# A mixture-of-experts layer on one core: gate turning, down biases and the norm weights' spread move from expert pair 14 to pair 10

**Profiler page.** One profiled execution on the slowest core, in us unless ns is written; L12 is line 12 of the kernel. 1 busy time (PEld: TensorE's weight loads), 2 busy tenths in 40 slices (PEclk: granted clock), 3 DMA queues, 4 the chain that ended last, 5 costly groups with the idle time before them and its releaser, 6 DMA issues.

```text
span 1046.8 us, 12083 instructions
## 1 busy us (share of the span) xinstructions
PE 975.9 (93%) x4950; PEld 423.7 (40%) x4950; DVE 253.1 (24%) x498; ACT 106.7 (10%) x166; POOL 16.1 (2%) x25
## 2 busy tenths in 40 slices
PE   9999999999999898897989898997989898999987
PEld 8675534343434242433334242434324242434322
DVE  2564442222222122212112122212112112213111
ACT  2332310001000000001000100001000100001002
POOL 1000010100000000000000000000000000000000
PEclk9999999999999999999999999999999999999999
DMA  9972799999999999999999999999999999999996
GB/s 315 403 318 95 275 378 422 410 423 428 428 429 429 426 429 428 431 427 428 428 430 428 428 430 428 430 428 428 429 430 428 428 430 428 430 422 423 421 419 232
DMA packets 47374, 421.20 MB, mean 402 GB/s; under 512 B 7409, under 2 KB 10353, under 8 KB 19826
## 3 DMA queue, kind: packets, MB, share of 16 engines
q1 hardware_dynamic: 41104, 413.94, 94.4%
q10 hardware_dynamic: 6242, 6.85, 2.1%
HBM read 419.73 MB, written 1.05 MB: 402 GB/s over the span
## 4 chain that ended last, share of the span: by engine, by line
PE 65%; DMA 32%; ACT 1%; issue 1%; DVE 1%; SPq 0%; POOL 0%; DVEq 0%; ACTq 0%; POOLq 0%
PE bank L629 64%; DMA ring<-in_w_up 29%; DMA ring<-in_w_down 2%; ACT work L587 1%; PE bank L1015 1%; DMA x<-in_x 0%; SPq L321 0%; DVE work L1098 0%; PE bank L1003 0%; DVE work L1426 0%; ACT work L471 0%; PE bank L775 0%; PE bank L643 0%; ACT work L621 0%; ACT work L614 0%
## 5 line engine op out<-in xcount | busy, mean ns | idle before, releaser
L629 PE MATMUL bank<-ring,work 128*64 128x512 f32 (+1 forms) x3208 | 748.6, 602 | 59.8 <-DMA ring<-in_w_up 41.7
L629 PEld LDWEIGHTS bank<-ring,work 128*64 128x64 f32 (+1 forms) x3208 | 257.7, 141 | 517.5 <-issue 516.9
L629 PE MATMUL bank<-work 128*32 128x32 f32 (+4 forms) x624 | 75.4, 299 | 2.1 <-POOL work L433 1.8
L1379 DVE TENSOR_SCALAR work<-bank 128x512 f32<-128x512 f32 x32 | 22.1, 692 | 209.7 <-PE bank L629 209.7
L1415 DVE COPY work<-bank 128x512 f32<-128x512 f32 x15 | 10.4, 691 | 237.6 <-PE bank L629 237.6
L629 PEld LDWEIGHTS bank<-work,hn 128*128 128x128 f32 x512 | 58.6, 192 | 12.2 <-issue 12.2
L629 PE MATMUL bank<-work,hn 128*128 128x128 f32 x512 | 61.9, 279 | 0.0
L629 PEld LDWEIGHTS bank<-work 128*32 128x32 f32 (+3 forms) x624 | 37.3, 139 | 43.3 <-issue 40.8
L1402 DVE TENSOR_SCALAR work<-bank 128x512 f32<-128x512 f32 x32 | 22.1, 692 | 94.7 <-PE bank L629 94.6
L1421 DVE TENSOR_TENSOR x<-bank,x 128x512 f32<-128x512 f32 x60 | 41.5, 692 | 11.1 <-PE bank L629 11.0
L629 PE MATMUL bank<-work,ring 128*128 128x256 f32 x192 | 42.2, 380 | 0.0
(11 more groups left out here) (150 smaller groups left out, 247.6 us busy)
## 6 DMA issues: line engine op xcount, KB each, us to landing
ring<-in_w_gate SPq DMA_DIRECT2D x56, 2048.0 KB, 26.9
ring<-in_w_up SPq DMA_DIRECT2D x52, 2048.0 KB, 26.4
ring<-in_w_down SPq DMA_DIRECT2D x50, 2048.0 KB, 26.9
ring<-in_w_up SPq DMA_DIRECT2D x22, 1024.0 KB, 26.8
ring<-in_w_down SPq DMA_DIRECT2D x20, 1024.0 KB, 8.7
ring<-in_w_gate SPq DMA_DIRECT2D x15, 1024.0 KB, 26.9
ring<-in_w_in SPq DMA_DIRECT2D x4, 2048.0 KB, 21.3
ring<-in_w_out SPq DMA_DIRECT2D x2, 2048.0 KB, 21.3
```

Source lines behind the costliest of these rows:

```text
L629: return pe.matmul(o, l, r, start=first, stop=last)
L1379: dve.tensor_scalar(by_row(gt, h), in_rows(bank[h][:]), LIMIT, None, ALU.min)\
```

**Timings so far.**

- time, median of 3 (us): 1049.66 (1048.99 to 1050.35)
- the profiled execution, its time and span (us): 1048.56, 1046.8
- TensorE busy: 975.9 us, 93%
- VectorE, ScalarE busy: 253.1 us (24%), 106.7 us (10%)
- transfers: 421.20 MB, mean 402 GB/s
- chain that ended last: TensorE 65%, transfers 32%, all else 3%

**Reference program.**

```python
def moe(h, ...):
    logits = t @ w_r + b_r
    top_logit, top_e = lax.top_k(logits, 4); gate = softmax(top_logit)
    # for each expert e, over its tokens xb:
    gt = jnp.minimum(xb @ w_g[e] + b_g[e], 7.0)
    up = jnp.clip(xb @ w_u[e] + b_u[e], -7.0, 7.0)
    act = (up + 1.0) * (gt * jax.nn.sigmoid(1.702 * gt))
    y = act @ w_d[e] + b_d[e]              # times the token's gate, summed over its 4 experts
x = x + moe(rmsnorm(x, norm2_g), ...)
return rmsnorm(x, norm_f_g)                # norm_f_g: 1,024 weights
```

**Change tried.** The written-out pair 14 keeps its special transfers (`late`), and loses the three pieces of work. A new written-out body holds pairs 10 and 11 (`EXTRA = LAST - 2 = 5`), with the three pieces in pair 10; pairs 12 and 13 follow in a loop of their own. `turn_gates` now waits for the adds of pair 9 in place of those of pair 13. The turned gates lie in the constants, where masks of the mixer were, the norm row in the first partition of `spare`; both had lain in `xn`. The new arguments `spread` and `biased` choose the pair in which TensorE waits for the copied norm weights and VectorE adds the biases.

```diff
+EXTRA = LAST - 2
-        gatesT = xn[1][:, 0:P]
+        gatesT = const("masks")[:, 0:P]
 # ScalarE
-            with act.Fori(0, LAST) as n:
+            with act.Fori(0, EXTRA) as n:
                 for i in range(2):
                     pair_steps(n, i, n * 2 + i)
-            aside_used(act, 3)
-            dma(xn[0][0:1, :], A["norm_f_g"].rearrange("(o d) -> o d", o=1), "normf_in")
-            aside_used(act, 4)
+            for k in (3, 4):
+                aside_used(act, k)
+            dma(spare[0:1, :], A["norm_f_g"].rearrange("(o d) -> o d", o=1), "normf_in")
             act.wait_ge(sem("gatesT_done"), 1)
             act.copy(gatesT, bank[4][:, 0:P]).then_inc(sem("gatesT_ready"), 1)
-            pair_steps(LAST, 0, PAIRS - 2, True)
-            pair_steps(LAST, 1, PAIRS - 1)
+            pair_steps(EXTRA, 0, EXTRA * 2, True)
+            pair_steps(EXTRA, 1, EXTRA * 2 + 1)
+            with act.Fori(EXTRA + 1, BODIES) as n:
+                for i in range(2):
+                    pair_steps(n, i, n * 2 + i)
 # TensorE
             def turn_gates():
-                pe.wait_ge(sem("added"), ADDED + PAIRS * 4 - 8)
+                pe.wait_ge(sem("added"), ADDED + EXTRA * 8)
...
-                    mm(bank[4 + nh][:], ones[0:1, :], xn[0][0:1, nh * HALF:(nh + 1) * HALF],
+                    mm(bank[4 + nh][:], ones[0:1, :], spare[0:1, nh * HALF:(nh + 1) * HALF],
...
-                if late:
+                if spread:
                     pe.wait_ge(sem("normf_copied"), NH)
...
-            with pe.Fori(1, LAST) as n:
+            with pe.Fori(1, EXTRA) as n:
+                for i in range(2):
+                    pair_steps(n, i, n * 2 + i)
+            pair_steps(EXTRA, 0, EXTRA * 2, {2: turn_gates}, {0: down_biases, 2: spread_gain}, spread=True)
+            pair_steps(EXTRA, 1, EXTRA * 2 + 1)
+            with pe.Fori(EXTRA + 1, LAST) as n:
                 for i in range(2):
                     pair_steps(n, i, n * 2 + i)
             over = overflowed(pe)
-            pair_steps(LAST, 0, PAIRS - 2, {2: turn_gates}, {0: down_biases, 2: spread_gain}, True)
+            pair_steps(LAST, 0, PAIRS - 2, late=True)
             pair_steps(LAST, 1, PAIRS - 1, {2: lambda: left_x(0), 3: lambda: left_x(1)}, {}, True, True)
 # VectorE
-            with dve.Fori(0, LAST) as n:
+            with dve.Fori(0, EXTRA) as n:
                 for i in range(2):
                     pair_steps(n, i, n * 2 + i)
-            pair_steps(LAST, 0, PAIRS - 2, biased=True)
+            pair_steps(EXTRA, 0, EXTRA * 2, biased=True)
+            pair_steps(EXTRA, 1, EXTRA * 2 + 1)
+            with dve.Fori(EXTRA + 1, LAST) as n:
+                for i in range(2):
+                    pair_steps(n, i, n * 2 + i)
+            pair_steps(LAST, 0, PAIRS - 2)
             pair_steps(LAST, 1, PAIRS - 1, last=True)
```

More of the change, by code:

```diff
@@ L992, in next_rows, with pair_steps @@
                 gather()
-            def pair_steps(n, i, pair, gate={}, during_up={}, late=False, last=False, operand=None):
+            def pair_steps(n, i, pair, gate={}, during_up={}, late=False, last=False, operand=None, spread=False):
                 p = n * 2 + i
```

**Estimate beforehand.** The weight stream was taken to bound the kernel from pair 1 on. The -4.4 us in pair 14 was given back wholly as waiting, about 0 at the end, perhaps -0.3 us: 1049.4 us, range 1047.0 to 1051.6 us.

**After the run.** The kernel needs nearly the same time, 0.17% more.

The changed kernel takes 1051.07 us (median of 21, 1049.47 to 1053.47) against 1049.23 us before (median of 21, 1047.93 to 1050.35). The ratio is 1.0017, with a 95% interval of 1.0011 to 1.0023: slower by 1.8 us, a small difference but a real one. The profiled execution took 1050.70 us, span 1048.9 us.

What follows compares the result with a forecast made beforehand.

Steps and rivals of the forecast that it cites:

- The work itself: Pair 14: removing 4.42 us of TensorE's work only makes it wait that much longer for weights in pair 15.
- Its place in pair 10: Pair 10: TensorE idles 2.61 us in some 10 us stretches, the queue is as deep; about two pairs pay it back.
- The price of written-out code: Written-out bodies: more code adds a little instruction traffic, an estimated few tenths of a us.
- The wait of 0.87 us in pair 14: TensorE in pair 14: waiting for the turned gates' copy, 0.87 us, counted in the 4.42 us of moved work.
- The 0.3 us for earlier transfers: Late stretch at 415 GB/s, not 428: slots freed earlier, perhaps -0.3 us at the end.
- the gain of 2.7 us if the lower rate late in the kernel came from TensorE's lag: Late 415 GB/s stretch: if slots freed late cause it, some 2.7 us back, 1047.0 us; faster by over 0.2%: 0.18.
- The loss of up to 2 us by the clock: Just ahead of the last 13.65 us: more waiting, a granted clock of 0.83, costing up to 2 us.

**Why the prediction was right on the work and wrong on the code.**

The main cause: writing pairs 10 and 11 out and giving pairs 12 and 13 a loop of their own makes the engines fetch more instructions (30 packets of 16 KB on the instruction queue, against 21), and each fetch sets back by about 1.55 us one of the 16 transfer engines that carry the weights. With the layout alone changed and all work left in pair 14, the kernel took 1051.29 us against 1049.43 us, 1.86 us more; the whole change cost 1.84 us.

- **The work itself: right.** It was forecast that taking it from pair 14 only lengthens TensorE's waits for weights. The waits grew by 3.55 us, just what the moved matmuls had taken, though in pair 14 itself and not in pair 15 as forecast. With the work dropped altogether the kernel took 1049.89 us, no less than before.
- **Its place in pair 10: right.** The slack and the depth of the transfer queue were to take the work up within about two pairs. TensorE waited for weights 0.90, 1.69 and 0.42 us even in that pair, and the transfer of up weights that lands in it at 720.08 us was 0.86 us behind that of before, against 0.81 us a pair earlier: no step. With the work in pair 12, two pairs closer to the end but with 25 packets, the kernel took 0.91 us more than before, and the change 1.84 us.
- **The price of written-out code: the step that failed.** It was put at "a few tenths of a us", with no row behind it, and the forecast of 0.3 us faster then left it out of its sum. It measured 1.86 us, and the kernel became slower. By bytes it would have been small: 8 packets of 16 KB at 428 GB/s are 0.3 us. Even the setback of 1.55 us, if the 16 engines shared it evenly, would be 0.10 us a packet. The four kernels with more code give 0.19 to 0.23 us a packet, about twice as much (0.12 us in the one with 21 packets more, if its median holds a loss by the clock of 1.46 us). The reason shows in the traces: a packet sets one engine back; the weight queue is never empty, so that engine has no gap to catch up in; and a transfer is complete only with its slowest engine. A packet costs the full 1.55 us when it falls on the slowest engine (with the layout alone changed, 4.07 to 5.62 us behind the first), a part when it falls on one less than 1.55 us ahead of it (in the changed kernel at 783 us an engine went from 2.08 to 3.64 us, and the last signal moved by 0.91 us), and nothing when it falls on one farther ahead (at 803 us from 2.07 to 3.63 us, with the last at 3.67 us). In the transfer that released TensorE's last piece of work the first and the last of the 16 signals lay 5.40 us apart, before the change 3.12 us.
- **The wait of 0.87 us in pair 14: misread.** It was put down to the copy of the turned gates and counted with the moved work. After the change, without gates in that pair, TensorE waits 1.22 us at the same point, and with the work dropped 1.94 us. Before the change the last signal of a weight transfer lies at 934.57 us, and TensorE goes on at 934.66 us: the wait ended with the weights. The work was worth 3.55 us and not 4.42 us. This did not change the forecast, since both were taken as absorbed.
- **The 0.3 us for earlier transfers, and the gain of 2.7 us if the lower rate late in the kernel came from TensorE's lag: neither came.** Both rested on a single stretch of 10 us at 415 GB/s. From 900 to 950 us the rate was 424 GB/s and from 950 to 1000 us 422 GB/s, both before and after, though TensorE had 3.55 us less to do.
- **The loss of up to 2 us by the clock: not here, but real.** The changed kernel's profiled execution had the full clock from 900 to 1040 us. With the work dropped, and with all of TensorE's pairs written out, the profiled executions had half the clock for 3.4 us in TensorE's last stretch: 16 matmuls took 5.35 us and not 3.65 us, and the work after them began 1.46 us late. How often this comes in the other runs is not known.

That 1051.07 us still lies within the stated 1047.0 to 1051.6 us, and within 0.2% of before, is luck: the upper end was there for the clock and not for the code.

The Trainium skill, page "Runtime: NRT & Kernel Launch", section "Instruction fetch mechanics", says that an engine's instruction store is refilled in blocks of 16 KiB, and that TensorE's holds 128 KiB. The packets of 16,384 bytes agree, and so does the loop, which drew no packet on q8 from 314 to 928 us before the change: its body of two pairs is an estimated 69 KB of TensorE's code, from 21 packets for five more bodies written out. The same section calls the cost of crossing a block "mostly hidden". For the fetching engine this may hold; for a kernel whose transfer engines have no gap the runs differ, with about 0.2 us a block, and the measurement decides.

That the completion waits for the slowest of 16 agrees with the Trainium skill, page "DMA: Bandwidth & Descriptors", section "Why a DMA increments its semaphore by 16 and not by 1": the engines finish independently, and the semaphore counts them.

What stays open: which engine each packet falls on. The trace has no engine numbers, and the sorted signals show only that one of them moves. Why a packet that takes 1.06 us itself sets its engine back by 1.55 us is not shown either. How the extra packets divide between TensorE's and the other engines' code was not tried with the layout of the change; with TensorE's code alone written out further, the kernel had 21 packets more.

**What to carry to other kernels.**

In a kernel bound by transfers, code is part of the traffic: a body that leaves a loop has to be fetched, each 16 KB of it cost about 0.2 us here, and the gain of moving work off a stretch has to beat that. Ask first whether the engine that is relieved waits for transfers soon after; if it does, work that it sheds buys only waiting. A transfer share of 1.00 says that the engines are busy on average and not that they are level: look at the spread of a transfer's 16 signals.

**What the runs showed of the hardware.**

- A 16 KB instruction packet took 1.06 us itself (median), while weights filled the queue, and set one of the 16 signals of the weight transfers back by about 1.55 us; the other 15 did not move. At 428 GB/s over 16 engines this is the time of an estimated 41 KB of weights on one engine. The setback lasted until the end of the stream.
- With no instruction packets in flight the spread of the 16 signals did not shrink by itself. From 330 to 680 us it was 2.3 to 2.5 us before the change, 1.9 us without the work, 2.1 us with the work in pair 12 and 4.1 us with the layout alone changed; after the change it crept from 2.4 to 2.7 us. With packets it reached 5.40 us at the end after the change, and 7.33 us with all of TensorE's pairs written out.
- Half the clock for 3.4 us lengthened 16 matmuls from 3.65 to 5.35 us.
